# A SwiGLU FFN at the end of a trunk block: the down products run two chunks behind their gate and up products

### Which function is being tuned?

```python
hn = _rmsnorm(h, ffn_norm_g[i])
g = jnp.einsum('bld,df->blf', hn, w_gate[i])      # D_FF = 2816
u = jnp.einsum('bld,df->blf', hn, w_up[i])
h = h + jnp.einsum('blf,fd->bld', jax.nn.silu(g) * u, w_down[i])
h = _rmsnorm(h, final_norm_g)
```

### What does the change do?

The down products of chunk f - 2, in place of f - 1, follow the gate and up products of chunk f, and the weights are laid out in memory in that order. TensorE turns chunk f - 1 behind all four pieces of chunk f. ScalarE's and VectorE's split of the transposed chunk (`act_high`, `act_low`) moves one chunk down in their queues. The last chunks end with both transposes ahead of the last two down products. The number of matmuls, of pieces and of buffers stays as it was.

```diff
--- before.py
+++ after.py
@@ -61,12 +61,13 @@
     GU0 = WO0 + KD
     CHUNKS = (SPLITS - GU0) // 6
     FC = 256
+    LAG = 2
 
     def gu_piece(f, j):
-        return GU0 + j if f == 0 else GU0 + 4 + 6 * (f - 1) + j
+        return GU0 + 4 * f + j if f < LAG else GU0 + 4 * LAG + 6 * (f - LAG) + j
 
     def dn_piece(f, j):
-        return GU0 + 4 + 6 * f + 4 + j if f + 1 < CHUNKS else SPLITS - 2 + j
+        return GU0 + 4 * LAG + 6 * f + 4 + j if f + LAG < CHUNKS else SPLITS - 2 * (CHUNKS - f) + j
 
 
     NR, NR_SOON, NR_LATE = 7, 4, 7
@@ -664,8 +665,10 @@
             for f in range(CHUNKS):
                 silu(f)
                 some(2)
-                act_high(f)
+                if f:
+                    act_high(f - 1)
                 some(4)
+            act_high(CHUNKS - 1)
             for half in range(2):
                 act.wait_ge(y_added, half + 1)
                 if half == 0:
@@ -921,8 +924,10 @@
             for f in range(CHUNKS):
                 product(f)
                 some(2)
-                act_low(f)
+                if f:
+                    act_low(f - 1)
                 some(4)
+            act_low(CHUNKS - 1)
             for half in range(2):
                 cols = slice(half * BANK, (half + 1) * BANK)
                 dve.wait_ge(*((y_half, CHUNKS) if half == 0 else (piece_used, SPLITS - WO0)))
@@ -1173,39 +1178,35 @@
                     last = pe.transpose(ps[:, t_bank(use), j * P:(j + 1) * P], act_f[:, f % 2, j * P:(j + 1) * P], ident[:, :])
                 last.then_inc(t_ready, 1)
 
-            def down(f, js):
+            def down(f):
 
                 pe.wait_ge(act_lo_done, f + 1)
                 a = (act_hi, act_lo)
-                for j in js:
+                for j in range(2):
                     pe.wait_ge(*lo_of(dn_piece(f, j)))
                 for half in range(2):
-                    for j in js:
+                    for j in range(2):
                         w = split_of(dn_piece(f, j))
                         for s, m in PASSES:
                             last = pe.matmul(ps[:, D_BANKS[half], :], a[s][:, f % 2, j * P:(j + 1) * P], w[m][:, half * BANK:(half + 1) * BANK],
                                              start=(f == j == 0 and s == m == 0), stop=(f == CHUNKS - 1 and j == 1 and s == 1))
-                    if half == 0 and js[-1] == 1:
+                    if half == 0:
                         last.then_inc(y_half, 1)
-                last.then_inc(piece_used, len(js))
+                last.then_inc(piece_used, 2)
 
             gate_up(0, 0)
             transpose_h(1)
             for j in range(1, 4):
                 gate_up(0, j)
             for f in range(1, CHUNKS):
-                gate_up(f, 0)
-                gate_up(f, 1)
+                for j in range(4):
+                    gate_up(f, j)
                 transpose_act(f - 1)
-                gate_up(f, 2)
-                gate_up(f, 3)
-                if f == CHUNKS - 1:
-                    down(f - 1, (0,))
-                    transpose_act(f)
-                    down(f - 1, (1,))
-                else:
-                    down(f - 1, (0, 1))
-            down(CHUNKS - 1, (0, 1))
+                if f >= LAG:
+                    down(f - LAG)
+            transpose_act(CHUNKS - 1)
+            for f in range(CHUNKS - LAG, CHUNKS):
+                down(f)
 
 
 def kernel(**inputs):
@@ -1243,10 +1244,11 @@
         both = np.concatenate([gate[:, :, f], up[:, :, f]], axis=2)
         return [both[2 * j:2 * j + 2].transpose(1, 0, 2).reshape(P, 1024) for j in range(4)]
 
-    pieces += gate_up(0)
-    for f in range(1, CHUNKS):
-        pieces += gate_up(f) + [w_down[f - 1, 0], w_down[f - 1, 1]]
-    pieces += [w_down[CHUNKS - 1, 0], w_down[CHUNKS - 1, 1]]
+    pieces += gate_up(0) + gate_up(1)
+    for f in range(2, CHUNKS):
+        pieces += gate_up(f) + [w_down[f - 2, 0], w_down[f - 2, 1]]
+    for f in range(CHUNKS - 2, CHUNKS):
+        pieces += [w_down[f, 0], w_down[f, 1]]
     weights = np.ascontiguousarray(np.stack(pieces))
 
     def per_channel(v):
```

### What did one profiled run look like?

How to read it: one execution, slowest core, us unless ns; L and a number is a source line. 1 busy time by engine, 2 the same in 40 slices (tenths; PEclk the granted TensorE clock), 3 DMA queues, 4 the chain that set the end, 5 groups by cost and what they waited for, 6 DMA issues and landing times.

```text
span 302.8 us, 4300 instructions; the slowest of 8 cores (296.7 to 302.8 us)
## 1 busy us (share of the span) xinstructions
PE 280.9 (93%) x1574; PEld 246.9 (82%) x1575; DVE 225.7 (75%) x307; ACT 153.8 (51%) x231; POOL 91.6 (30%) x74
## 2 busy tenths in 40 slices
PE   6779989999999999997999989998999999999692
PEld 2769979998898999997999967786888888887571
DVE  1589424789879988899454698568988998888654
ACT  3696204421136122340245477858777778767632
POOL 3074023004459937690220062990000000000001
PEclk9988999999999999999999999999999999999988
DMA  6999415878320010102020049999999999999801
GB/s 121 278 325 319 156 69 148 261 201 217 150 62 9 2 69 3 70 0 71 0 69 2 0 127 290 291 330 343 330 347 317 313 329 353 333 336 310 295 14 69
DMA packets 16005, 55.48 MB, mean 183 GB/s; under 512 B 1776, under 2 KB 2544, under 8 KB 15984
## 3 DMA queue, kind: packets, MB, share of 16 engines
q1 hardware_dynamic: 15984, 55.20, 57.6%
HBM read 54.67 MB, written 0.52 MB: 182 GB/s over the span
## 4 chain that ended last, share of the span: by engine, by line
PE 44%; DVE 23%; DMA 17%; POOL 6%; ACT 5%; issue 3%; SPq 1%; POOLq 0%; ACTq 0%; DVEq 0%
DVE conv L713 9%; PE ps L1164 9%; PE ps L1025 8%; PE ps L984 8%; DMA raw<-weights 7%; PE ps L1007 6%; DMA raw_v<-weights 6%; PE ps L1186 5%; DMA xt_raw<-window_t 4%; DVE gates L813 3%; DVE early L719 3%; POOL late L473 3%; PE ps L1079 2%; PE ps L1043 2%; DVE w_lo L805 2%
## 5 line engine op out<-in xcount | busy, mean ns | idle before, releaser
L1025 PE MATMUL ps<-ht_hi,early 128*128 128x346 f32 (+1 forms) x288 | 72.9, 326 | 0.7 <-DVE u L690 0.7
L1025 PEld LDWEIGHTS ps<-ht_hi,early 128*128 128x128 f32 x288 | 50.4, 188 | 1.9 <-issue 1.6
L1025 PE MATMUL ps<-ht_lo,early 128*128 128x346 f32 (+1 forms) x144 | 46.2, 321 | 0.0
L713 DVE SCALAR_TENSOR_TENSOR conv<-u,par,conv 128x128 f32<-128x128 f32 x68 | 33.1, 547 | 0.1
L1164 PE MATMUL ps<-late,h_hi 128*128 128x512 f32 x96 | 31.8, 414 | 0.0
L565 ACT ACTIVATE k_hi<-k_f 128x346 fp32r<-128x346 f32 (+1 forms) x12 | 5.7, 491 | 46.5 <-DVE k_f L784 46.5
L498 POOL TENSOR_SCALAR var<-sumsq 128x1 f32<-128x1 f32 x1 | 0.2, 191 | 91.9 <-ACT junk L673 91.9
L719 DVE TENSOR_TENSOR late<-raw,late 128x1024 fp32r<-128x1024 f32 x20 | 23.9, 1220 | 4.7 <-ACT late L527 4.7
L1025 PEld LDWEIGHTS ps<-ht_lo,early 128*128 128x128 f32 x144 | 27.1, 188 | 0.0
L1007 PE MATMUL ps<-ht_hi,early 128*128 128x346 f32 (+1 forms) x96 | 22.3, 361 | 4.8 <-DVE ht_lo L741 2.7
L719 DVE TENSOR_TENSOR early<-raw,early 128x1024 fp32r<-128x1024 f32 x17 | 23.8, 1418 | 3.2 <-ACT early L527 3.2
(11 more groups left out here) (161 smaller groups left out, 606.0 us busy)
## 6 DMA issues: line engine op xcount, KB each, us to landing
raw<-weights SPq DMA_DIRECT2D x54, 512.0 KB, 10.6
raw_v<-weights SPq DMA_DIRECT2D x13, 512.0 KB, 18.1
raw_w<-weights SPq DMA_DIRECT2D x9, 512.0 KB, 18.9
raw_floor<-weights SPq DMA_DIRECT2D x8, 512.0 KB, 19.2
xt_raw<-window_t SPq DMA_DIRECT2D x7, 520.0 KB, 8.2
raw_q<-weights SPq DMA_DIRECT2D x4, 512.0 KB, 19.3
raw_u<-weights SPq DMA_DIRECT2D x4, 512.0 KB, 19.1
raw<-weights SPq DMA_DIRECT2D x2, 384.0 KB, 9.2
```

What stands on the lines that cost most here:

```text
L713: dve.scalar_tensor_tensor(out=conv[:, c, :], in0=u[:, c, i:i + P], scalar=conv_w[:, c, HALO - i:HALO - i + 1], in1=conv[:, c, :], op0=ALU ...
L1025: last = pe.matmul(ps[:, unit_bank(i), 0:cols], w[s][:, k, :], ht[m][:, k, c0:c0 + cols], start=(k == 0 and s == m == 0), stop=(k == KD - ...
```

### How fast was the old version?

| what | value |
|---|---|
| times, two runs | 305.09 and 312.27 us, median 308.68 us |
| the profiled execution | 304.48 us, span of its slowest core 302.8 us |
| spans of its eight cores | 296.7 to 302.8 us |
| TensorE matmul busy | 280.9 us (93%) |
| VectorE busy | 225.7 us (75%) |
| ScalarE busy | 153.8 us (51%) |
| read from HBM | 54.67 MB, mean 182 GB/s |
| from 200 us on, ScalarE waiting for the transposes of the chunks | 11.4 us in 7 waits |
| from 200 us on, TensorE waiting for `act_f` | 3.7 us in 2 waits |

### Faster or slower?

About level: a run takes 0.46% more time than it did.

| what | before | changed |
|---|---|---|
| median of all times | 305.44 us (27 runs) | 306.38 us (28 runs) |
| ratio, changed to before | | 1.0046, 95% interval 1.0025 to 1.0067 |
| the profiled execution, span of its slowest core | 304.48 us, 302.8 us | 306.25 us, 304.5 us |
| TensorE matmul busy in that span | 280.9 us | 279.3 us |
| VectorE busy in that span | 225.7 us | 225.7 us |

The change made the kernel slower by 0.46%, about 1.4 us. The 306.38 us lie inside the predicted range, and the predicted 306.8 us is 0.4 us off. But 306.8 us stood under the 308.68 us given as the time before, so as a forecast of the difference it pointed the wrong way, although its text added 1 us.

The account below looks back on a forecast made before the run. The prediction took weight arrival and VectorE's queue to bound the FFN's end. 305 us undisturbed, plus 1 us (0.7 us at the end, a possible 1.5 us stall), plus room for disturbed runs, gave 306.8 us, range 303.5 to 311.5 us.

Parts of the forecast that it names:

- the arrival of the weights and VectorE's queue set the end: FFN near its end: TensorE catches up with the weights (1.58 us per piece, used in about 1.4 us); no size given.
- The saved wait of 1.3 us at the start: FFN start: TensorE's removed wait for the first chunk's activation, lost again as the low part comes at 216.4 us.
- The sum: Whole kernel: plus 1 us on the 305 us of an undisturbed run, and some room for disturbed ones.
- the down products of chunk 8 wait for their low part until 288.8 us: FFN end: they run from 288.8 to 291.5 us, last transpose about 291.7 us, TensorE ends about 297.3 us.
- 0.7 us more than before: FFN end: TensorE ends at 297.3 us against 296.6 us, with 24 down matmuls behind its last transpose against 18.
- A further stall: FFN end: a stall that lowers the clock, as seen before behind a wait, may add 1.5 us.
- disturbed runs: Whole kernel: runs for which the forecast left some room above the 305 us of an undisturbed run plus 1 us.
- The other side: FFN: splits run ahead, TensorE's 2.4 us wait and slow matmuls go, about 301 us; no chance of its own given.

### Why the prediction had the path at the end right and the direction of its number wrong

The main cause, as the runs show it: the change made two paths through the FFN longer by about 1.5 us each, TensorE's own and the one through the last weights. Shortening only one of them again gained nothing, as the other still held the loss; with both shortened the loss was gone.

- The path of TensorE's own work grew by 1.4 us. With half of the weight bytes loaded, TensorE took 86.7 us for the FFN (from the first product of gate and up to the last matmul) in the kernel before, and 88.15 us in the changed one, or 89.5 us where the clock fell behind the wait at the start. The cause of most of it: the small low part of chunk 0 stands in VectorE's queue behind large weight splits, and TensorE waits for it. The waits there are 0.2 us for the product of chunk 1 and 2.16 us for the low part of chunk 0, on every core, against 1.35 us before. That is 1.0 of the 1.4 us. The rest was not split further.
- The path through the last weights grew by 1.5 us. From VectorE's last weight split to TensorE's last matmul it is 5.0 us before and 6.5 us after, each on seven of eight cores. Behind the last transpose stand 24 matmuls in place of 18, and six matmuls at 0.23 us are 1.4 us.

The measured 0.46% is 1.4 us. With the low part of chunk 0 alone put ahead of two splits, the ratio to the kernel before was 1.0054, with 6.5 us from the last split to the last matmul on all cores; a wait of 1.0 us for the next low part was left. With the last product alone put ahead of the last splits, the mean span of a core was 301.2 us, against 301.1 us in the changed kernel and 299.5 us in the kernel before, on the same chip; the ratio, 1.0032 with an interval from 0.9991 to 1.0072, does not decide by itself. With all low parts and the last product ahead of the splits, the ratio was 0.9975 (interval 0.9950 to 0.9999), with 3.5 to 5.1 us from the last split to the last matmul. That last kernel moved the low parts of all chunks; the first low part and the last product without the others were not run together, so the share of the low parts in between is not known.

Point by point, with each step of the prediction told in short:

1. "Neither bytes nor matmuls change, and the arrival of the weights and VectorE's queue set the end." Right as far as it goes. The stretch from 260 to 270 us has a DMA share of 0.98. With half the bytes the time from the last split to the last matmul grew from 6.5 to 10.8 us in the changed kernel, and its wait for the low part near 270 us was gone. What it leaves out is that TensorE's own path is nearly as long: where it was left as it is and only the end was shortened, nothing was gained.
2. "The saved wait of 1.3 us at the start is lost again, as the low part of chunk 0 stands behind two pieces until 216.4 us." Right in kind, and booked too low. The low part ran at 216.71 us and TensorE waited 2.16 us for it. By the prediction's own times (216.4 us against the 213.6 us at which TensorE wants it) the new wait is 2.8 us against 1.3 us saved, which is not a draw; measured it was 2.36 to 2.40 us against 1.35 us, 1.0 us more. The sum had nothing for it. The prediction did not see either that the clock can fall behind this wait. It did on five of eight cores of the profiled execution (granted clock 0.89 to 0.91 from 205 to 220 us); with half the bytes such a fall cost 1.4 us (89.55 against 88.15 us). The page "TensorE: Matmul & The Clock Gate" of the Trainium skill calls the instruction queues of ScalarE and VectorE "strict FIFO" (the table at its head). By that rule the low part waits for its place, and the trace agrees: chunk 0 was turned at 208.11 us, its high part was made at 214.08 us and its low part at 216.71 us, each in the order of the queue.
3. "At the end the down products of chunk 8 wait for their low part until 288.8 us, the last transpose comes at 291.7 us, TensorE ends at 297.3 us." Right: 288.7, 291.5 and 297.4 us on core 2, from whose rows the times were worked out, and 289.7, 292.6 and 298.5 us on core 4, the slowest of the changed kernel.
4. "That is 0.7 us more than before." Mis-sized. It compared with the end of the slowest core of the kernel before, 5.67 us behind the last split: slow matmuls had held up its last product, which waited 0.51 us. The other seven cores had 5.0 us, and the step is 1.5 us there.
5. "A further stall may lower the clock at the end and add 1.5 us." It did not on seven of eight cores of the changed kernel (6.5 us each). It did with every low part moved forward and the last product left behind the last splits (ratio 1.0104): the last transpose waited 2.87 us on one core, and from the last split to the last matmul it became 9.2 us.
6. The sum, "plus 1 us on the 305 us of an undisturbed run", was near the measured 1.4 us. The number forecast, 306.8 us, is this 306 us and 0.8 us of room for what the prediction calls disturbed runs. It stands against a median of 308.68 us, the middle of only two runs, 305.09 and 312.27 us. Against that it says 0.6% faster, while the kernel became 0.46% slower. The failed step is the base of the sum: the difference was added to 305 us, and the time before that the forecast is compared with is 308.68 us, 3.7 us above it, where the room is only 0.8 us. With 27 runs in place of two the median before was 305.44 us. That 306.8 us is 0.4 us from the measured median is luck in part, as a slowdown booked too low and the room added to it offset each other.
7. The other side, "the splits run ahead as ScalarE no longer waits for the transposes, and about 301 us follow". ScalarE's wait for them did fall, from 11.4 us in seven waits to 1.8 us in one, and TensorE's wait of 2.39 us for the product of chunk 9 is gone. It bought nothing: the last split ended at 286.4 to 291.9 us, where it was 285.6 to 291.1 us before. Only with half the bytes loaded did the splits run ahead, to 280.8 to 282.4 us against 284.8 to 287.1 us. With the low parts and the last product placed ahead of the splits the kernel was 0.25% faster than before.

### What carries over to other kernels?

When products are moved one more stage behind the work that feeds them, look at two things ahead of the waits that the move removes: where the small conversion of each stage now stands in the in-order queue between large ones, and how many matmuls are left behind the last transpose. Place the last small steps ahead of the last large ones. Measure from the end of the last split of a streamed weight to the last matmul on every core: a constant length on all cores (here 6.5 us) that grows when the bytes are halved (to 10.8 us) says that the arrival of the weights holds the end. It does not say that a shorter tail pays: here the engine's own path was nearly as long, and only with both shortened did the time come back. When a fix of one wait gains nothing, it can still be half of the fix. Taking away one wait can even make a kernel slower (here ratio 1.0104), when the engine then reaches a later wait and its clock falls there. And when a forecast is a sum on a time before, compare it with that same time.

### What did the runs show of the hardware that was not expected?

A wait of 2.2 us in the middle of dense matmuls lowered TensorE's clock on some cores and not on others. With half of the weight bytes loaded in the changed kernel, three of the six cores with a mean clock of 0.97 and over kept 1.00 from 205 to 220 us and three fell to 0.89, with the same hole in the same place, and the three with the fall took 1.4 us longer for the FFN (89.55 against 88.15 us). With every low part of the activations moved forward, a wait of 2.87 us on one core was followed by matmuls 0.43 us apart in place of 0.23 us. Such a hole was then worth more than its own length on part of the cores, and the slowest core counts.
